# Down products of the first two FFN groups by seven block products instead of eight, with seven residual updates on VectorE

## The chip, the cores and the metric

The kernel runs on the 8 NeuronCores of one Trainium2 chip, one sequence of 2048 tokens and 16 sampled tokens per core, with no traffic between the cores. The time is that of the slowest core, in device microseconds.

## The reference, cut to what matters

Two layers, each with two SwiGLU FFNs around a convolutional mixer, 1024 channels, hidden width 2816. The FFN is what the change touches; there are four.

```python
def swiglu(x, w_gate, w_up, w_down):
    return (jax.nn.silu(x @ w_gate) * (x @ w_up)) @ w_down

for i in range(DEPTH):                                   # DEPTH = 2
    x = x + 0.5 * swiglu(rms_norm(x, ffn1_norm[i]), ffn1_w_gate[i], ffn1_w_up[i], ffn1_w_down[i])
    x = x + mixer_i(rms_norm(x, mix_norm[i]))
    x = x + 0.5 * swiglu(rms_norm(x, ffn2_norm[i]), ffn2_w_gate[i], ffn2_w_up[i], ffn2_w_down[i])
y = rms_norm(x, final_norm)
```

## The kernel before

The residual X (8 blocks of 128 channels by 2064 columns, fp32), the normalised input XN (bf16) and the hidden tile HB (bf16) stay in SBUF. The columns are cut into five tiles, four of 412 and one of 416. The hidden width of 22 blocks goes in three groups of 6, 8 and 8 blocks (`FFN_GROUPS`). For each group the gate and up products of its blocks are computed and gated into HB, and then the down products of these blocks, whose results are added to X at half weight. Down results of the third group end the FFN and are done tile by tile with the next norm (`tiled_final_stage`).

The order of all work is one generator, `Order`, written by hand; each engine walks it and issues its own part, and waits follow from named signals. Weights come in units of 2048 elements per partition (a pair of output blocks, bf16, cast by the load) through a ring of six slots; a `refill` step on GpSimd's queue waits until a unit was read for the last time and loads the unit that is six ahead. PSUM has six banks for products, handed out in turn; a bank is free again when its reader is done.

Most gate and up products already go by seven block products (`seven_products`): two row blocks by two column tiles (a pair of tiles, p = 0 or 1) and the contraction in two halves, in Strassen's manner in the variant that shares sums. It needs four sums of the weights (`weight_sums`, on GpSimd, ahead, in two sets of eight buffers) and four of the input (`column_sum`, on VectorE, once per FFN and pair of tiles). The seven products accumulate in three banks; ScalarE copies a bank to SBUF where a partial result is needed twice (`first_copy`, `second_copy`, `third_copy`), and VectorE adds the copy into another bank (`sum11`, `sum22`, `sum12`, L1395). The fifth tile is done by plain products, and so are the first pair of blocks of each FFN and the whole first group of the first FFN.

The down products of all groups are plain: for each of 8 output blocks m and each of 5 tiles a group of 6 or 8 matmuls into one bank, and one update of X on VectorE (`scalar_tensor_tensor`, L1419: bank times 0.5 plus X). The matmuls of all these stages are issued by one helper at L922.

```python
                for m in range(KC):
                    if m == 4:
                        yield from self.weight_sums(f, j0 + n)
                    for ti in range(NT):
                        yield "down", f, gi, m, ti, self.bank()
```

## Time and profile before

| | |
|---|---|
| median of 3 runs | 2256.21 us (lowest 2254.77) |
| profiled execution, its own time | 2252.91 us |
| its span on the slowest core (core 6) | 2251.4 us |
| spans of the 8 cores | 2248.2 to 2251.4 us, granted clock 0.997 to 0.998 |
| TensorE busy | 2225.0 us (99%), 13578 matmuls |
| VectorE busy | 1226.9 us (54%), 2099 instructions |
| ScalarE busy | 790.3 us (35%) |
| GpSimd busy | 805.0 us (36%), 756 instructions |

The profile is one execution, seen on its slowest core. PE is TensorE, DVE is VectorE, ACT is ScalarE and POOL is GpSimd. A row of the timeline gives the start and the length in us, engine, line, operation, what it writes and reads, how many in a row, and in brackets the idle time before it with what ended it. The records of matmuls overlap each other, so the pace of TensorE is read from the number in a stretch and not from the length of one.

### The profile page before, as it was taken

How to read it: one execution, taken by the hardware profiler on the slowest of the kernel's cores; microseconds unless marked ns; L12 is line 12 of the kernel's file. 1: busy time of each engine (PE TensorE's matmuls, PEld its weight loads, DVE VectorE, ACT ScalarE, POOL GpSimd, SP SyncE). 2: the span in 40 equal slices, each digit the busy share in tenths (PEclk: the TensorE clock that was granted, in tenths of full speed). 3: DMA queues.
4: the chain of work that ended last, by engine and by line, in shares of the span. 5: the costliest groups of instructions: out<-in, count | busy, mean ns of one | idle time of the engine just before them, and what ended most of it. 6: DMA issues, size and time to landing. Idle time of an engine off the chain costs nothing.

```text
span 2251.4 us, 34117 instructions; the slowest of 8 cores (2248.2 to 2251.4 us)
## 1 busy us (share of the span) xinstructions
PE 2225.0 (99%) x13578; PEld 1231.8 (55%) x13578; DVE 1226.9 (54%) x2099; ACT 790.3 (35%) x1492; POOL 805.0 (36%) x756
## 2 busy tenths in 40 slices
PE   8999999999999999999999999999999999999998
PEld 3555555555445555555555555555555555555554
DVE  3365444563578654444565544456655665544446
ACT  4414224442476314214443141344322441330444
POOL 2343043430576343034361332325100552422425
PEclk9999999999999999999999999999999999999999
DMA  9243424257402243323333243331423244333224
GB/s 210 29 57 38 48 29 48 47 71 173 85 2 31 36 57 38 47 29 38 38 46 40 38 49 46 38 38 19 59 38 31 29 52 52 38 38 47 35 32 151
DMA packets 189263, 116.47 MB, mean 52 GB/s; under 512 B 12336, under 2 KB 186576, under 8 KB 189104
## 3 DMA queue, kind: packets, MB, share of 16 engines
q0 software_dynamic: 170048, 90.66, 32.0%
q1 hardware_dynamic: 18512, 22.78, 3.5%
q8 instruction: 107, 1.75, 0.3%
q10 hardware_dynamic: 544, 0.85, 0.1%
q14 instruction: 52, 0.43, 0.1%
HBM read 183.29 MB, written 14.88 MB: 88 GB/s over the span
## 4 chain that ended last, share of the span: by engine, by line
PE 95%; DMA 2%; DVE 1%; POOL 1%; ACT 1%; issue 0%; SPq 0%; DVEq 0%; POOLq 0%; ACTq 0%
PE ps L922 92%; PE ps L1058 2%; DMA arena<-xT 1%; DVE arena L1349 1%; DMA arena<-vb 0%; PE ps L1077 0%; DMA vb<-arena 0%; POOL arena L1607 0%; ACT L1186 0%; POOL arena L1580 0%; DVE arena L1419 0%; DVE arena L1344 0%; ACT arena L1186 0%; SPq L1706 0%; POOL arena L858 0%
## 5 line engine op out<-in xcount | busy, mean ns | idle before, releaser
L922 PE MATMUL ps<-arena 128*128 128x412 bf16 (+1 forms) x12239 | 2141.4, 337 | 3.0 <-DVE arena L1349 2.7
L922 PEld LDWEIGHTS ps<-arena 128*128 128x128 bf16 x12239 | 1192.1, 98 | 952.3 <-DVE arena L1349 7.5
L1225 ACT ACTIVATE arena<-ps 128x412 f32<-128x412 f32 x456 | 234.4, 514 | 669.4 <-PE ps L922 669.4
L1395 DVE TENSOR_TENSOR ps<-arena,ps 128x412 f32<-128x412 f32 x456 | 269.2, 591 | 291.1 <-ACT arena L1225 215.2
L1419 DVE SCALAR_TENSOR_TENSOR arena<-ps,arena 128x412 f32<-128x412 f32 (+1 forms) x479 | 280.5, 587 | 241.0 <-PE ps L922 240.3
L1607 POOL TENSOR_TENSOR arena<-arena 128x412 f32<-128x412 f32 (+3 forms) x222 | 236.3, 1064 | 178.5 <-ACT arena L1161 164.4
L1349 DVE SCALAR_TENSOR_TENSOR arena<-arena,ps 128x412 bf16<-128x412 f32 (+2 forms) x270 | 164.8, 639 | 70.4 <-ACT ps L1190 70.3
L1356 DVE TENSOR_TENSOR arena<-arena,ps 128x416 bf16<-128x416 f32 (+1 forms) x136 | 79.1, 585 | 224.6 <-ACT arena L1215 224.5
L1161 ACT ACTIVATE arena<-arena 128x412 f32<-128x412 f32 (+1 forms) x254 | 135.8, 545 | 177.0 <-DVE arena L1419 115.9
L1571 POOL DMA_DIRECT2D arena<-ffn_w_gate x43 | 38.7, 900 | 444.0 <-PE ps L922 442.4
L1405 DVE TENSOR_TENSOR arena<-arena,ps 128x412 bf16<-128x412 f32 x304 | 176.8, 582 | 24.0 <-ACT arena L1234 0.5
L1234 ACT ACTIVATE arena<-ps 128x412 f32<-128x412 f32 x304 | 147.2, 513 | 82.4 <-DVE ps L1395 82.4
L1215 ACT ACTIVATE arena<-ps 128x416 f32<-128x416 f32 (+1 forms) x136 | 69.9, 516 | 277.3 <-PE ps L922 272.6
L1571 POOL DMA_DIRECT2D arena<-ffn_w_down x48 | 42.2, 881 | 301.7 <-PE ps L922 301.7
L1571 POOL DMA_DIRECT2D arena<-ffn_w_up x43 | 38.1, 886 | 186.4 <-PE ps L922 186.4
L1646 POOL TENSOR_TENSOR arena<-arena 128x512 bf16<-128x512 bf16 x76 | 88.2, 1160 | 26.0 <-DMA arena<-ffn_w_gate 17.4
L1651 POOL TENSOR_TENSOR arena<-arena 128x512 bf16<-128x512 bf16 x76 | 92.3, 1214 | 6.0
L1647 POOL TENSOR_TENSOR arena<-arena 128x512 bf16<-128x512 bf16 x76 | 89.9, 1183 | 0.0
L1649 POOL TENSOR_TENSOR arena<-arena 128x512 bf16<-128x512 bf16 x76 | 89.6, 1179 | 0.0
L1058 PE MATMUL ps<-arena 128*32 128x512 bf16 x1088 | 64.7, 380 | 1.7 <-issue 1.2
L1447 DVE SCALAR_TENSOR_TENSOR arena<-ps,arena 128x412 bf16<-128x412 f32 (+1 forms) x40 | 25.6, 643 | 50.6 <-ACT arena L1242 50.6
L1571 POOL DMA_DIRECT2D arena<-b_w_in x12 | 10.5, 885 | 110.6 <-PE ps L922 110.6
(95 smaller groups left out, 676.6 us busy)
## 6 DMA issues: line engine op xcount, KB each, us to landing
arena<-ffn_w_gate POOLq DMA_DIRECT2D x43, 512.0 KB, 8.2
arena<-ffn_w_up POOLq DMA_DIRECT2D x43, 512.0 KB, 10.0
arena<-ffn_w_down POOLq DMA_DIRECT2D x32, 512.0 KB, 9.5
yT<-arena SPq DMA_DIRECT2D x16, 412.0 KB, 3.3
arena<-ffn_w_down POOLq DMA_DIRECT2D x16, 384.0 KB, 7.6
arena<-a_w_pw POOLq DMA_DIRECT2D x12, 512.0 KB, 14.1
arena<-b_w_in POOLq DMA_DIRECT2D x12, 512.0 KB, 9.2
vb<-arena SPq DMA_DIRECT2D x8, 512.0 KB, 5.7
```

Source lines behind the costliest of these rows:

```text
L922: mm = e.matmul(psum[:, b, 0:w], lhs, rhs, start=(k == 0 and not onto), stop=(k == len(terms) - 1), skip_group_check=onto)
L1058: mm = e.matmul(psum[32 * g:32 * g + 32, b, :], DGW[:, sl * 4 + g, j, :], V4[:, c * 4 + g, VPAD - j:VPAD - j + PW], start=(j == 0), stop=( ...
L1161: e.activation(out=ring[:, 1 + i % nr, 0:w], in_=X[:, m, t0:t0 + w], func=AF.Square)._wait_ge(*must(x_of_norm(n, ti, m))).then_inc(*square ...
L1225: e.activation(out=SQF[:, row, 0:TW], in_=psum[:, ba, 0:TW], func=AF.Copy)._wait_ge(*must(sevened.at(*q, i))).then_inc(*copied.up(*q, n))
L1234: e.activation(out=ST[:, s, 0:TW], in_=psum[:, bg, 0:TW], func=AF.Silu)._wait_ge(*must(ready)).then_inc(*silued.up(f, j + m, ti))
L1349: e.scalar_tensor_tensor(out=dst[:, c, t0:t0 + w], in0=X[:, c, t0:t0 + w], scalar=ccol(NORM_GAIN[n] + c), in1=root_of(n, ti, bank), op0=AL ...
L1395: e.tensor_tensor(out=psum[:, out, 0:TW], in0=SQF[:, row, 0:TW], in1=psum[:, other, 0:TW], op=ALU.add)._wait_ge(*must(ready)).then_inc(*qu ...
L1405: e.tensor_tensor(out=HB[:, jj, t0:t0 + TW], in0=ST[:, s, 0:TW], in1=psum[:, bu, 0:TW], op=ALU.mult)._wait_ge(*must(silued.at(f, j + m, ti ...
L1419: e.scalar_tensor_tensor(out=X[:, m, t0:t0 + w], in0=psum[:, b, 0:w], scalar=0.5, in1=X[:, m, t0:t0 + w], op0=ALU.mult, op1=ALU.add)._wait_ge(
L1571: e.dma_start(out=slot_view(u), in_=unit_source(u)).then_inc(*unit_in[SLOT[u]].up(u))
L1607: e.tensor_tensor(out=out[:, 0:w], in0=other[:, 0:w], in1=mine[:, 0:w], op=ALU.add).then_inc(*added.up(n, ti, m))
L1651: e.tensor_tensor(out=s3, in0=a12, in1=s1, op=ALU.subtract)._wait_ge(*must(weight_summed.at(f, j, kind, 1))).then_inc(*weight_summed.up(f, ...
```

## The change

The down products of the first two groups of each FFN are done by seven block products as well, for the tile pairs p = 0 and 1; the fifth tile stays plain. The third group stays as it was.

A step (`seven_downs`) is a pair of output blocks (mp = 0 to 3) with both tile pairs: 14 products, each 3 matmuls long in the 6-block group and 4 in the 8-block groups. Nothing is copied between banks and nothing is added in PSUM: a bank goes on accumulating after it has been read, and each time it holds something that an output needs, VectorE adds it into X at half weight (`down_add`), 7 updates per tile pair and 14 per step. Products 6, 7 and 4 of a tile pair accumulate onto the bank of product 1 and wait for the update that has read it; product 3 does so on the bank of product 5. Behind each step come the two plain products of the fifth tile with their updates.

The sums that this needs: four sums of the weights of each down unit, on GpSimd, and four sums of HB per group and tile pair, on VectorE (`h_sum`, the first one in place). They share the buffers of the input sums 2 and 4, so those are computed again for the next group, inside the last step of the down stage (mp = 3). Weight sums now have three places of four buffers, given in turn (`next_sums`): each next unit is summed as soon as the place is free, in the middle of a gate and up pass, so its GpSimd work stands ahead of the refills at the end of that pass. The sums on VectorE go through a list, `aside`, of which `spare(n)` issues up to n at fixed points of the program.

```diff
+    def seven_downs(self, f, gi, mp):
+        a0, b0, a1, b1, c0, c1 = [self.banks.popleft() for _ in range(6)]
+        self.banks.extend((b0, b1, c0, a0, c1, a1))
+        banks = (a0, b0, c0), (a1, b1, c1)
+        unit = f, "down", FFN_GROUPS[gi][0], mp
+        last = gi, mp, banks
+        for i, p, after in ((1, 0, "11a"), (1, 1, "11a"), (5, 0, "22c"), (2, 0, "11"), (6, 0, "12a"), (5, 1, "22c"), (2, 1, "11"),
+                            (6, 1, "12a"), (7, 0, "22a"), (3, 0, "12c"), (7, 1, "22a"), (4, 0, "21"), (3, 1, "12c"), (4, 1, "21")):
+            yield from self.seven(i, unit, banks[p], gi, p)
+            yield "down_add", unit, gi, mp, p, banks[p], after
+            if mp == 3:
+                if i == 6:
+                    self.x_sums(f, gi + 1, p, (2,))
+                if i == 4:
+                    self.x_sums(f, gi + 1, p, (4,))
+            if (i, p) in ((6, 1), (3, 0), (4, 0), (4, 1)):
+                yield from self.spare(1)
...
+                    if not last and j + 2 == j0 + n:
+                        self.h_sums(f, gi, 0)
+                    yield from self.seven_products(f, j, 1, release=True)
+                    if not last and j + 2 == j0 + n:
+                        self.h_sums(f, gi, 1)
                 for jj in range(2):
                     item = yield from self.products(f, j + jj, NT - 1)
                     yield from self.gate(item)
...
+                    yield from self.spare(3)
...
-            if gi < len(FFN_GROUPS) - 1:
-                for m in range(KC):
-                    if m == 4:
-                        yield from self.weight_sums(f, j0 + n)
-                    for ti in range(NT):
-                        yield "down", f, gi, m, ti, self.bank()
...
+            if not last:
+                yield from self.spare(8)
+                for mp in range(4):
+                    yield from self.seven_downs(f, gi, mp)
+                    for m in (2 * mp, 2 * mp + 1):
+                        yield "down", f, gi, m, NT - 1, self.bank()
+                        yield from self.spare(1)
+                        if f == 0 and gi == 0 and m < 4:
+                            self.x_sums(0, 0, m // 2, ((3, 1)[m % 2],))
+                    yield from self.next_sums()
+                    yield "refill", (f, "down", j0, mp), ("down", f, gi, 2 * mp + 1, NT - 1)
+                yield from self.spare(8)
...
+                if kind == "down":
+                    r = dict(FFN_GROUPS)[j] // 2
+                    of = HB
+                    summed_at = [None] + [h_summed.at(f, gi, p, t) for t in range(1, 5)]
+                    columns = [None] + [h_sum(p, t, r) for t in range(1, 5)]
+                    ready = {6: [part_added.at(unit, p, "11a")], 7: [part_added.at(unit, p, "12a")],
+                             4: [updated.at(FFN_FIRST_UPDATE[f] + gi, 2 * unit[-1] + 1, 2 * p + 1)], 3: [part_added.at(unit, p, "22c")]}.get(i, [])
...
+                one, two = {1: (HB[:, 0:r, n1], HB[:, 0:r, n0]), 2: (HB[:, r:n, n1], h_sum(p, 1, r)),
+                            3: (HB[:, r:n, n1], HB[:, 0:r, n1]), 4: (HB[:, r:n, n0], h_sum(p, 2, r))}[i]
+                e.tensor_tensor(out=h_sum(p, i, r), in0=one, in1=two, op=ALU.subtract).then_inc(*h_summed.up(f, gi, p, i))
...
+                for x in new(before):
+                    e.wait_ge(*x)
+                e.scalar_tensor_tensor(out=X[:, m, t0:t0 + TW], in0=psum[:, b, 0:TW], scalar=0.5, in1=X[:, m, t0:t0 + TW],
+                                       op0=ALU.mult, op1=ALU.add)._wait_ge(*must(ready)).then_inc(*done[0])
```

VectorE at the end of the last gate and up pass of the second FFN's 6-block group and the start of its down stage, before: sums in PSUM (L1395), gates (L1405, L1356), then the updates of X (L1419).

```order
L1405 TENSOR_TENSOR arena<-arena,ps 128x412
L1395 TENSOR_TENSOR ps<-arena,ps 128x412
L1405 TENSOR_TENSOR arena<-arena,ps 128x412
L1356 TENSOR_TENSOR arena<-arena,ps 128x416 x2
L1419 SCALAR_TENSOR_TENSOR arena<-ps,arena 128x412 x4
```

The same place now: L1540 is the sum in PSUM, L1550 and L1466 are the gates, L1509 is a sum of HB (1236 elements), L1524 the updates after block products.

```order
L1550 TENSOR_TENSOR arena<-arena,ps 128x412
L1509 TENSOR_TENSOR arena<-arena 128x1236
L1466 TENSOR_TENSOR arena<-arena,ps 128x416
L1509 TENSOR_TENSOR arena<-arena 128x1236 x2
L1509 TENSOR_TENSOR arena<-arena 128x3x412
L1466 TENSOR_TENSOR arena<-arena,ps 128x416
L1509 TENSOR_TENSOR arena<-arena 128x1236 x2
L1524 SCALAR_TENSOR_TENSOR arena<-ps,arena 128x412 x14
L1564 SCALAR_TENSOR_TENSOR arena<-ps,arena 128x416 x2
```

Six of the eight sums of HB stand here, five of them behind the gate of the last item but one and ahead of the first update; two more stand earlier in the same pass. In the first FFN's first group all eight stand in one piece ahead of the first update.

VectorE in the last step (mp = 3) of that down stage now; L1488 is an input sum of 1648 elements for the next group. Before, 8 updates of 412 columns and 2 of 416 stood there and no sum.

```order
L1524 SCALAR_TENSOR_TENSOR arena<-ps,arena 128x412 x8
L1488 TENSOR_TENSOR arena<-arena 128x1648
L1524 SCALAR_TENSOR_TENSOR arena<-ps,arena 128x412 x2
L1488 TENSOR_TENSOR arena<-arena 128x1648
L1524 SCALAR_TENSOR_TENSOR arena<-ps,arena 128x412 x2
L1488 TENSOR_TENSOR arena<-arena 128x1648
L1524 SCALAR_TENSOR_TENSOR arena<-ps,arena 128x412 x2
L1488 TENSOR_TENSOR arena<-arena 128x1648
L1564 SCALAR_TENSOR_TENSOR arena<-ps,arena 128x416 x2
```

Four sums now stand between the updates of this step.

GpSimd's queue from the last but one pass to the end of the last pass of the second FFN's 8-block group, before: four operations each for gate and up (L1646 to L1651), then the loads (L1571).

```order
L1649 TENSOR_TENSOR arena<-arena 128x512
L1651 TENSOR_TENSOR arena<-arena 128x512
L1571 DMA arena<-ffn_w_down 128x8x256 [waits produced]
L1571 DMA arena<-ffn_w_down 128x8x256
L1571 DMA arena<-ffn_w_gate 128x8x256 [waits produced]
L1571 DMA arena<-ffn_w_up 128x8x256
```

The same place now, with the sums of two down units (L1791 to L1795, four operations each; their later rows read alike).

```order
L1716 DMA arena<-ffn_w_down 128x8x256 [waits produced]
L1716 DMA arena<-ffn_w_down 128x8x256
L1791 TENSOR_TENSOR arena<-arena 128x512 [waits sevened,unit_in5]
...
L1791 TENSOR_TENSOR arena<-arena 128x512 [waits sevened,unit_in0]
...
L1716 DMA arena<-ffn_w_gate 128x8x256 [waits produced]
```

Between the two pairs of loads stand eight GpSimd operations that wait for products of the last pass and not for its end. Over the program TensorE has 13354 matmuls where it had 13578, VectorE 2383 instructions where it had 2099, GpSimd 884 where it had 756.

## Rows read from the trace of the kernel before

**Rows 1.** The page: busy time, the chain that ended last, two groups of instructions

```profile
PE 2225.0 (99%) x13578; PEld 1231.8 (55%) x13578; DVE 1226.9 (54%) x2099; ACT 790.3 (35%) x1492; POOL 805.0 (36%) x756
...
PE 95%; DMA 2%; DVE 1%; POOL 1%; ACT 1%; issue 0%; SPq 0%; DVEq 0%; POOLq 0%; ACTq 0%
...
L922 PE MATMUL ps<-arena 128*128 128x412 bf16 (+1 forms) x12239 | 2141.4, 337 | 3.0 <-DVE arena L1349 2.7
...
L1349 DVE SCALAR_TENSOR_TENSOR arena<-arena,ps 128x412 bf16<-128x412 f32 (+2 forms) x270 | 164.8, 639 | 70.4 <-ACT ps L1190 70.3
```

**Rows 2.** Who waited for whom, TensorE alone, largest wait of the main line

```profile
PE ps L922 <- DVE arena L1349: 2.7, 10, 0.9
```

**Rows 3.** Windows, second FFN: busy us (count) of PE, PEld, DVE, ACT, POOL, clock, DMA

```profile
792.10:834.00 41.90, 41.90 (x242) 23.40 (x240) 23.78 (x41) 0.12 (x1) 13.48 (x14) 1.00 0.51 63
834.00:935.00 101.00, 101.00 (x580) 56.29 (x578) 50.12 (x88) 42.53 (x88) 33.60 (x32) 1.00 0.30 37
935.00:990.90 55.90, 55.90 (x322) 31.26 (x321) 23.55 (x41) 0.47 (x1) 13.13 (x14) 1.00 0.38 48
```

**Rows 4.** Timeline of VectorE, end of the last pass, 8-block group, second FFN

```profile
926.71 0.58 DVE L1405 TENSOR_TENSOR arena<-arena,ps 128x412 bf16<-128x412 f32 x1
...
931.63 0.59 DVE L1356 TENSOR_TENSOR arena<-arena,ps 128x416 bf16<-128x416 f32 x1 [2.08 <-ACT arena L1215]
...
935.28 0.59 DVE L1419 SCALAR_TENSOR_TENSOR arena<-ps,arena 128x412 f32<-128x412 f32 x1 [0.26 <-PE ps L922]
```

**Rows 5.** Timeline of VectorE, the same place of the 6-block group

```profile
789.04 0.59 DVE L1356 TENSOR_TENSOR arena<-arena,ps 128x416 bf16<-128x416 f32 x1 [2.08 <-ACT arena L1215]
...
793.39 0.59 DVE L1419 SCALAR_TENSOR_TENSOR arena<-ps,arena 128x412 f32<-128x412 f32 x1 [0.45 <-PE ps L922]
```

**Rows 6.** Timeline of VectorE: an input sum alone, and four updates back to back

```profile
117.28 1.01 DVE L1369 TENSOR_TENSOR arena<-arena 128x1648 bf16<-128x1648 bf16 x1
118.20 1.25 DVE L1419 SCALAR_TENSOR_TENSOR arena<-ps,arena 128x412 f32<-128x412 f32 x2
...
140.55 2.06 DVE L1419 SCALAR_TENSOR_TENSOR arena<-ps,arena 128x412 f32<-128x412 f32 x4
```

**Rows 7.** Timeline, an input sum of VectorE beside weight sums of GpSimd

```profile
137.49 1.15 POOL L1647 TENSOR_TENSOR arena<-arena 128x512 bf16<-128x512 bf16 x1
...
138.22 2.41 DVE L1369 TENSOR_TENSOR arena<-arena 128x1648 bf16<-128x1648 bf16 x1
138.61 1.14 POOL L1649 TENSOR_TENSOR arena<-arena 128x512 bf16<-128x512 bf16 x1
139.82 1.81 POOL L1651 TENSOR_TENSOR arena<-arena 128x512 bf16<-128x512 bf16 x1
```

**Rows 8.** One line of input sums, lengths in ns (min/median/max)

```profile
L1369 DVE TENSOR_TENSOR arena<-arena x8: 1008/1077/2408, 117.3 to 1847.1; 128x1648 bf16<-128x1648 bf16 x8
```

**Rows 9.** Timeline of GpSimd, the eight operations of two units, first and last

```profile
860.67 1.18 POOL L1646 TENSOR_TENSOR arena<-arena 128x512 bf16<-128x512 bf16 x1
...
868.70 1.16 POOL L1651 TENSOR_TENSOR arena<-arena 128x512 bf16<-128x512 bf16 x1
```

**Rows 10.** Timeline, TensorE released by VectorE in the first norm

```profile
13.09 4.53 DVE L1349 SCALAR_TENSOR_TENSOR arena<-arena,ps 128x412 bf16<-128x412 f32 x8 [11.76 <-ACT ps L1190]
...
13.79 0.35 PE L922 MATMUL ps<-arena 128*128 128x412 bf16 x1 [0.87 <-DVE arena L1349]
```

**Rows 11.** Windows near the start, columns as in rows 3

```profile
13.40:16.90 3.50, 2.08 (x6) 0.58 (x6) 3.50 (x7) 0.00 (x0) 3.50 (x5) 0.90 1.10 295
16.90:20.30 3.40, 3.34 (x12) 1.39 (x12) 0.71 (x2) 1.41 (x1) 0.50 (x1) 0.60 1.18 256
```

**Rows 12.** First FFN: last gate, first down load, and landing time of such loads

```profile
89.64 1.68 POOL L1571 DMA_DIRECT2D arena<-ffn_w_down  x2 [18.16 <-PE ps L922]
...
112.08 0.59 DVE L1356 TENSOR_TENSOR arena<-arena,ps 128x416 bf16<-128x416 f32 x1 [2.23 <-ACT arena L1215]
...
arena<-ffn_w_down POOLq DMA_DIRECT2D x16, 384.0 KB, 7.6
```

More of the change, by code:

```diff
@@ new lines, in next_sums, with x_sums, h_sums, spare @@
+    def next_sums(self):
+        if self.sums_ahead:
+            unit = self.sums_ahead.popleft()
+            self.sum_place[unit] = self.nsum % 3
+            self.nsum += 1
+            yield "weight_sums", unit, self.sum_place[unit], self.nsum == 3
+    def x_sums(self, f, gi, p, which):
+        for i in which:
+            self.aside.append(("x_sum", f, gi, p, i))
+    def h_sums(self, f, gi, p):
+        for i in (3, 1, 2, 4):
+            self.aside.append(("h_sum", f, gi, p, i))
+    def spare(self, n):
+        for _ in range(n):
+            if self.aside:
+                self.made.add(self.aside[0])
+                yield self.aside.popleft()
@@ new lines, in seven, with seven_products @@
+    def seven(self, i, unit, banks, gi, p):
+        f = unit[0]
+        if i in (1, 5, 6, 7, 4):
+            kind = "h_sum" if unit[1] == "down" else "x_sum"
+            for need in {5: [1], 6: [2], 7: [3], 4: [4]}.get(i, []):
+                assert (kind, f, 0 if kind == "x_sum" and need in (1, 3) else gi, p, need) in self.made
+        yield "seven", i, unit, banks, gi, p, self.sum_place[unit]
+    def seven_products(self, f, j, p, release=False):
+        gi = sum(j >= j0 for j0, _ in FFN_GROUPS) - 1
@@ L366, in seven_products @@
-        yield ("sum22",) + u + key
+        g = "gate", (ga, gb, gc), f, j, p
+        u = "up", (ua, ub, uc), f, j, p
+        ug = (f, "gate", j), (ga, gb, gc), gi, p
+        uu = (f, "up", j), (ua, ub, uc), gi, p
+        key = f, j, p
+        yield from self.seven(1, *ug)
+        yield ("first_copy",) + g
+        yield from self.seven(2, *ug)
+        yield ("sum11",) + g
+        yield from self.seven(1, *uu)
+        yield ("first_copy",) + u
+        yield from self.seven(2, *uu)
+        yield ("sum11",) + u
@@ L1391, in vector @@
                 else:
[L1392 removed]
+                    out, other, ready, mark, n = bc, bc, sevened.at(unit, p, 3), copied.at(*q, 2), 12
                 for x in new(mark):
```

335 lines of the change are left out of this document (193 added, 142 removed).

## The prediction

> **What bounds the kernel now.** I read the page first: TensorE is busy for 2225.0 of 2251.4 us and the chain that ended last is 95% TensorE, 92% of the span on one line, L922, the matmul helper [rows 1]. Then the waits of TensorE: the longest entry of its main line is 2.7 us in ten waits, all near the start [rows 2]. So a matmul taken off the program is worth its full pace, as long as nothing new makes TensorE wait. Then three stretches of the second FFN (f = 1, count from 0): the down stage of its 6-row group, the gate and up stage that follows, and the down stage of its 8-row group [rows 3]. TensorE is busy in all of each, at the full granted clock; VectorE is busy 57%, 50% and 42%, GpSimd 32%, 33% and 23%. The 101.00 us of the middle one hold 580 matmuls: 0.1741 us each.
>
> **What is removed.** A down product of two row tiles by two column tiles took 8 blocks; it takes 7. Per pair of output rows and pair of column tiles, 7 products of 3 matmuls (6-row group) or 4 (8-row group) replace 24 or 32. That is 4 row pairs x 2 tile pairs x (24 - 21) = 24 in the first group and 4 x 2 x (32 - 28) = 32 in the second, 56 per FFN, 224 in all. 224 x 0.1741 = **39.0 us** off the path. The profiled execution took 2252.9 us; the median is 3.3 us above it. All below is summed against 2252.9 and 3.3 is added at the end.
>
> **The updates on VectorE.** Per step (one row pair, both tile pairs) 14 residual updates stand where 8 stood, 24 more per group, 192 in all. One lasts 0.585 us, but four back to back took 2.06 us [rows 6], so the pace is (2.06 - 0.585) / 3 = 0.492 us. TensorE brings a product every 3 x 0.1741 = 0.522 us in the 6-row group and every 0.697 us in the 8-row group. VectorE is 0.03 us faster than TensorE in the first and has room in the second, and each step ends in two products of the last column tile (2.1 us of TensorE, 1.0 of VectorE). The accumulating products must wait until VectorE has read the bank: the shortest distance is two products in between. TensorE went on 0.70 us after the start of the VectorE instruction that it waited for [rows 10], which lasts 0.64 (the group of L1349) [rows 1], so the hand-over is 0.06 and with an update of 0.585 it is 0.64 in all; against a cover of 1.04 us (6-row) that leaves 0.4 us of slack, against 1.39 us 0.7. So in a step without other VectorE work the updates cost **nothing**, but in the 6-row group a VectorE that is 0.4 us late shows at once on TensorE.
>
> The Trainium skill (VectorE: DVE Perf Modes, section The TRN2 errata) gives a PSUM-source operation 120 cycles plus one per element, an estimate of 0.554 us for 412 elements; by that 14 updates would need 7.76 us against TensorE's 7.31 in the 6-row group, and 16 steps would lose up to 7 us. The measured pace decides against it, and the sum does without it.
>
> **The sums inside the last step of a group.** Four input sums of 1648 elements for the next group stand behind updates 8, 10, 12 and 14 of the last step. Alone such a sum moves VectorE by 0.92 us (117.28 to 118.20) [rows 6]. 6-row group, from the end of product 8: update 9 starts at 1.43, its bank is free at 2.08, TensorE arrives at 3 x 0.522 = 1.57: 0.5 us; update 11 starts at 3.34, free at 3.98, TensorE arrives at 3.13: 0.85 us. Together 1.4 us. 8-row group: update 9 in time, update 11 0.5 us late. The first FFN has two more sums in steps 1 and 2: 0.5 us each.
>
> **The sums ahead of a down stage.** Here is the large term. The stage needs four sums of the hidden tile per tile pair. VectorE runs one before product 13 of the last gate and up pass, one behind it, three between the gates of the last two items and two behind the last, then the first update (the order of rows on the change). TensorE needs update 1 for its fifth product. Call T the moment when the down products may start. In the 8-row group of the second FFN the first update started at 935.28, one group of eight after T, so T = 933.87; the gate of the last item but one stands at 931.63, and a gate ahead of product 13 at 926.71 [rows 4]. At the same time GpSimd computes the weight sums of two down units, eight operations from the end of product 12, which is 2 products and 32 matmuls before T: T - 6.96. Eight of them took 9.2 us before (860.67 to 868.70 + 1.16) [rows 9], so they lie right on VectorE's sums. The two engines do not run such operations at once: a sum of VectorE that met GpSimd's took 2.41 us instead of 1.01, across two of GpSimd's, and one of GpSimd's took 1.81 instead of 1.14 [rows 7]; the eight sums of that line range from 1.008 to 2.408 us [rows 8]. If they take turns, seven sums of 0.92 and eight operations of 1.11 are done 15.3 us after T - 6.96; turn by turn with the gates between I get the first update at T + 8.0. Product 5 would start at T + 4 x 0.697 = 2.79 and starts at 8.0 + 0.64: **5.85 us**. Without any meeting the five sums behind 931.63 end at T + 3.4, and the wait is 1.2 us. These are the bounds; I take the upper one, since the rows show meetings wherever both engines had such work.
>
> 6-row group: sums of 1236 elements move VectorE by 0.06 + 0.86 x 3/4 = 0.70 us and GpSimd's 384-element operations by some 0.86 (both estimates, three quarters of the rows). 7 x 0.70 + 8 x 0.86 = 11.8; first update at T + 4.5 with T = 791.30 [rows 5]; product 5 would start at T + 2.09 and starts at T + 5.14: **3.05 us**, 1.0 without meetings. VectorE is then behind by some 0.8 us, which costs 0.3 more at product 11.
>
> First FFN, 6-row group: all eight sums stand in one piece behind the last gate (112.08, then 0.5). 8 x 0.70 = 5.6 us; product 5 waits 5.1 us if alone. The unit of which the third weight sum is made is loaded behind the first weight sums, which wait for a landing of 7.6 us after the load of 89.64 [rows 12]; by that it falls at 113.9 to 117.4, on these sums: up to 4 x 0.86 more. I take **8 us**.
>
> **The sum.** 8-row groups 4 x (5.85 + 0.5) = 25.4; 6-row groups of FFNs 1 to 3: 3 x (3.05 + 0.3 + 1.4) = 14.3; of FFN 0: 8 + 0.3 + 1.0 + 1.4 = 10.7. Together 50.4 us of new waits against 39.0.
>
> **The clock.** The granted clock was 0.60 from 16.90 to 20.30 after a stretch, 13.40 to 16.90, in which TensorE ran six matmuls [rows 11], that is 1.2 GHz for most of it. At half clock 3.4 us of matmuls lose 1.7 us. Five of the eight stages begin with a wait of over 5 us. Bounds: no fall, and eight falls, 14 us. I take two falls, 3.4 us. The Trainium skill (TensorE: Matmul & The Clock Gate, section HAM oscillation) lets waits between groups of matmuls drop the clock again and again; by that rule all eight stages would pay, and the time would be 10 us above mine.
>
> **What costs nothing.** GpSimd gains 32 weight sums of four operations: 16 x 4.6 + 16 x 3.4, 128 us on an engine busy 36%. On its queue the loads of weights stand behind the weight sums; at worst a load goes out 9 us later. A landing takes 8 to 10 us and the ring is six units deep, that is over 20 us ahead, so I cost it at nothing; if that cover is gone a late unit stalls TensorE by the rest. The sums of the normalised input in the first gate and up passes fall in VectorE idle stretches of 2.06 us (like the one before 931.63), nothing.
>
> **Forecast.** 2252.9 - 39.0 + 50.4 + 3.4 = 2267.7; plus 3.3 is **2271 us**, own range 2257 to 2286.
>
> **Rivals.** (A) *The engines hardly meet, and the saving stays.* The waits are then 4 x 1.7 + 3 x 2.7 + 7.8 = 22.7 us, no fall of the clock: 2252.9 - 16.3 + 3.3 = 2240. For it: the median of the eight sums of one line is 1.077 us [rows 8], since half of them met nothing; against: GpSimd's eight operations begin with the same product that frees VectorE's sums. (B) *VectorE becomes the bound of the 6-row down stages, and the kernel is slower.* Place: the 14 updates of a step, on one X tile after another, several of which wait for an update of VectorE itself. It decides from a pace of 0.522 us per update. If each were taken at its whole duration plus the 0.06 us of a hand-over, 0.645, a step needs 9.03 us against 7.31: 1.7 x 16 steps = 27.5 us more, 2298. Against: the four in 2.06 us. (C) *All stages lose clock, GpSimd goes first at each meeting.* Then 10 us of clock and 1 to 2 us per stage more: 2290. (D) *The change does not shorten TensorE's queue, or a weight unit comes late*: the order shows 224 matmuls fewer, so only the second remains; three late units of 9 us would give 2298.
>
> **How the numbers follow.** Forecast 0.50; A, or between A and the forecast, 0.29; B 0.07; C 0.11; D 0.03. From 2243 to 2292 leaves out some of A, all of B above 2292 and D, under 0.2 together. A measurement can tell about 2% of this kernel from no change, that is under 2211 or over 2301. Faster by that needs more than the 39 us that are there: 0.01. Slower: the upper part of B, C and D, 0.05.
>
> **What would show it.** L922 with 224 fewer matmuls; new waits of TensorE for the line of the seven updates, longest 5 to 8 us, one at product 5 of each of eight down stages and small ones in each last step; no waits in the steps between; VectorE sums of the hidden tile up to 2.4 us long with GpSimd's operations stretched beside them; a granted clock under 1 behind the long waits. The prediction is wrong if the sums stay near 1.0 us (then A), if the middle steps of the 6-row groups stretch beyond 9.4 us (then B), or if TensorE waits for a load.

## The result and the profile after

The changed kernel took 2289.32 us in the median, against 2256.21 us for the kernel before; the ratio is 1.0141, 95% interval [1.0121, 1.0161]. That is 32 us slower: under the 2% line of the chances, but the interval excludes 1, and it is more than twice the 15 us that I forecast. Medians here are over all executions, and the ratios leave out those in which the cores of one die ran several per cent longer at a lower clock. The profiled execution took 2289.32 us; its slowest core has a span of 2287.8 us, and all eight lie between 2283.1 and 2287.8 us at a granted clock of 0.987 to 0.989. Before, the clock was 0.997 or 0.998 on every core.

The page after: busy times, the chain that ended last, and the matmul helper (L1013 now), the seven updates (L1524) and the sums of the hidden tile (L1509). These answer to [rows 1].

```profile
PE 2211.6 (97%) x13354; PEld 1213.4 (53%) x13354; DVE 1430.7 (63%) x2383; ACT 790.8 (35%) x1492; POOL 970.7 (42%) x884
...
PE 88%; DVE 6%; DMA 2%; issue 2%; ACT 1%; POOL 1%; SPq 0%; DVEq 0%; POOLq 0%
...
L1013 PE MATMUL ps<-arena 128*128 128x412 bf16 (+1 forms) x12015 | 2126.2, 339 | 52.6 <-DVE arena L1524 43.9
...
L1524 DVE SCALAR_TENSOR_TENSOR arena<-ps,arena 128x412 f32<-128x412 f32 x448 | 246.8, 584 | 30.4 <-PE ps L1013 11.6
...
L1509 DVE TENSOR_TENSOR arena<-arena 128x1236 bf16<-128x1236 bf16 (+1 forms) x64 | 85.7, 1349 | 2.1
```

TensorE has 224 matmuls fewer, yet its busy time fell by only 13.4 us instead of 39. Idle time before the helper rose from 3.0 to 52.6 us. Fewer matmuls at a longer mean (339 ns against 337) is the first sign of the clock: 12,015 records are 2 ns longer.

Who waited for whom, TensorE alone. It answers to [rows 2].

```profile
PE ps L1013 <- DVE arena L1524: 43.9, 24, 5.5
...
PE ps L1013 <- DVE arena L1509: 4.9, 1, 4.9
PE ps L1013 <- DVE arena L1459: 3.1, 12, 0.9
```

The first two are new, 48.8 us in 25 waits. Where they stand, by the timeline of TensorE: the first FFN's first down stage, then the head and the last step of the 6-row stage of the second FFN, then the head and last step of its 8-row stage.

```profile
120.79 2.22 PE L1013 MATMUL ps<-arena 128*128 128x412 bf16 x6 [4.91 <-DVE arena L1509]
126.97 11.32 PE L1013 MATMUL ps<-arena 128*128 128x412 bf16 x54 [3.96 <-DVE arena L1524]
...
817.98 32.46 PE L1013 MATMUL ps<-arena 128*128 128x412 bf16 x183 [3.13 <-DVE arena L1524]
850.97 1.22 PE L1013 MATMUL ps<-arena 128*128 128x412 bf16 x6 [0.53 <-DVE arena L1524]
852.89 7.34 PE L1013 MATMUL ps<-arena 128*128 128x412 bf16 x41 [0.69 <-DVE arena L1524]
...
964.70 47.07 PE L1013 MATMUL ps<-arena 128*128 128x412 bf16 x252 [5.50 <-DVE arena L1524]
1012.12 3.16 PE L1013 MATMUL ps<-arena 128*128 128x412 bf16 x17 [0.35 <-DVE arena L1524]
```

Between the waits nothing stops TensorE: 183 and 252 matmuls in one piece, which are the middle steps. The third and fourth FFN repeat 3.13, 5.50 and 0.34.

What VectorE and GpSimd do ahead of the wait of 5.50 us (timeline of the slowest core; L1466 are gates, L1791 to L1795 weight sums). The last gate but one and the first update answer to [rows 4].

```profile
954.64 0.58 DVE L1466 TENSOR_TENSOR arena<-arena,ps 128x416 bf16<-128x416 f32 x1
955.14 5.24 DVE L1509 TENSOR_TENSOR arena<-arena 128x1648 bf16<-128x1648 bf16 x3
955.70 1.92 POOL L1791 TENSOR_TENSOR arena<-arena 128x512 bf16<-128x512 bf16 x1
957.59 1.92 POOL L1792 TENSOR_TENSOR arena<-arena 128x512 bf16<-128x512 bf16 x1
959.47 1.92 POOL L1793 TENSOR_TENSOR arena<-arena 128x512 bf16<-128x512 bf16 x1
960.31 0.57 DVE L1466 TENSOR_TENSOR arena<-arena,ps 128x416 bf16<-128x416 f32 x1
960.80 3.34 DVE L1509 TENSOR_TENSOR arena<-arena 128x1648 bf16<-128x1648 bf16 x2
961.47 1.80 POOL L1795 TENSOR_TENSOR arena<-arena 128x512 bf16<-128x512 bf16 x1
...
964.07 2.06 DVE L1524 SCALAR_TENSOR_TENSOR arena<-ps,arena 128x412 f32<-128x412 f32 x4
```

Three sums that need 3.06 us alone last 5.24, and each weight sum 1.92 instead of 1.15: the two engines take turns, one operation each. The last gate stands behind them, 5.67 us after the one before it; then two more sums, then the first update.

Windows around that wait, columns as in [rows 3]: up to the last block before it, the wait, and what follows.

```profile
955.00:959.10 4.10, 4.10 (x25) 2.15 (x22) 4.00 (x4) 0.52 (x1) 4.10 (x3) 1.00 0.00 0
959.10:964.70 5.60, 0.10 (x2) 0.01 (x1) 5.50 (x6) 0.00 (x0) 5.52 (x5) 0.88 0.00 0
964.70:970.10 5.40, 5.40 (x16) 2.37 (x17) 3.18 (x6) 0.00 (x0) 0.31 (x1) 0.50 1.27 161
970.10:976.00 5.90, 5.90 (x35) 3.27 (x34) 4.14 (x8) 0.00 (x0) 1.96 (x2) 0.99 0.23 31
```

This is the step that I mis-sized. In the 5.40 us behind the wait TensorE is busy all the time, at a granted clock of 0.50, the lower of its two levels, and completes 16 matmuls where 5.40 / 0.1741 = 31 fit. Fifteen are lost, 2.6 us, on top of the wait; the busy column alone would never show it.

### The profile page after: what moved, and what is told of

Read it like the earlier page. It is cut to its first block, busy times and chain, and to the rows that moved or that the text cites. A ratio compares the mean times of both kernels' runs of the same rounds, so it can differ in the third digit from the quotient of the medians.

```text
span 2287.8 us, 34485 instructions; the slowest of 8 cores (2283.1 to 2287.8 us)
## 1 busy us (share of the span) xinstructions
PE 2211.6 (97%) x13354; PEld 1213.4 (53%) x13354; DVE 1430.7 (63%) x2383; ACT 790.8 (35%) x1492; POOL 970.7 (42%) x884
## 4 chain that ended last, share of the span: by engine, by line
PE 88%; DVE 6%; DMA 2%; issue 2%; ACT 1%; POOL 1%; SPq 0%; DVEq 0%; POOLq 0%
PE ps L1013 86%; DVE arena L1509 3%; PE ps L1168 2%; DMA arena<-xT 1%; DVE arena L1524 1%; DVE ps L1540 1%; DVE arena L1550 1%; DMA arena<-vb 0%; DVE arena L1459 0%; PE ps L1187 0%; DMA vb<-arena 0%; DVE arena L1488 0%; POOL arena L1725 0%; ACT arena L1335 0%; POOL arena L1752 0%
## 5 line engine op out<-in xcount | busy, mean ns | idle before, releaser
L1013 PE MATMUL ps<-arena 128*128 128x412 bf16 (+1 forms) x12015 | 2126.2, 339 | 52.6 <-DVE arena L1524 43.9
L1013 PEld LDWEIGHTS ps<-arena 128*128 128x128 bf16 x12015 | 1172.8, 98 | 1005.5 <-DVE arena L1524 58.7
L1540 DVE TENSOR_TENSOR ps<-arena,ps 128x412 f32<-128x412 f32 x456 | 269.3, 591 | 278.1 <-ACT arena L1335 204.3
L1791 POOL TENSOR_TENSOR arena<-arena 128x512 bf16<-128x512 bf16 (+1 forms) x108 | 126.7, 1173 | 713.9 <-PE ps L1013 693.7
L1524 DVE SCALAR_TENSOR_TENSOR arena<-ps,arena 128x412 f32<-128x412 f32 x448 | 246.8, 584 | 30.4 <-PE ps L1013 11.6
L1466 DVE TENSOR_TENSOR arena<-arena,ps 128x416 bf16<-128x416 f32 (+1 forms) x136 | 79.0, 584 | 196.6 <-ACT arena L1325 196.6
L1550 DVE TENSOR_TENSOR arena<-arena,ps 128x412 bf16<-128x412 f32 x304 | 176.8, 582 | 24.4 <-DVE ps L1540 0.5
L1564 DVE SCALAR_TENSOR_TENSOR arena<-ps,arena 128x412 f32<-128x412 f32 (+1 forms) x223 | 129.6, 585 | 80.2 <-PE ps L1013 79.9
L1792 POOL TENSOR_TENSOR arena<-arena 128x512 bf16<-128x512 bf16 (+1 forms) x108 | 136.8, 1267 | 0.0
L1795 POOL TENSOR_TENSOR arena<-arena 128x512 bf16<-128x512 bf16 (+1 forms) x108 | 133.0, 1231 | 8.5
L1793 POOL TENSOR_TENSOR arena<-arena 128x512 bf16<-128x512 bf16 (+1 forms) x108 | 132.4, 1226 | 0.0
L1509 DVE TENSOR_TENSOR arena<-arena 128x1236 bf16<-128x1236 bf16 (+1 forms) x64 | 85.7, 1349 | 2.1
L1488 DVE TENSOR_TENSOR arena<-arena 128x1648 bf16<-128x1648 bf16 x60 | 72.3, 1206 | 0.0
L1716 POOL DMA_DIRECT2D arena<-ffn_w_gate x43 | 39.4, 915 | 55.5 <-PE ps L1013 55.5
## 6 DMA issues: line engine op xcount, KB each, us to landing
arena<-a_w_pw POOLq DMA_DIRECT2D x12, 512.0 KB, 13.6
```

The lines of the kernel that those rows point to most:

```text
L1013: mm = e.matmul(psum[:, b, 0:w], lhs, rhs, start=(k == 0 and not onto), stop=(k == len(terms) - 1), skip_group_check=onto)
L1509: e.tensor_tensor(out=h_sum(p, i, r), in0=one, in1=two, op=ALU.subtract).then_inc(*h_summed.up(f, gi, p, i))
L1524: e.scalar_tensor_tensor(out=X[:, m, t0:t0 + TW], in0=psum[:, b, 0:TW], scalar=0.5, in1=X[:, m, t0:t0 + TW], op0=ALU.mult, op1=ALU.add)._w ...
L1540: e.tensor_tensor(out=psum[:, out, 0:TW], in0=SQF[:, row, 0:TW], in1=psum[:, other, 0:TW], op=ALU.add)._wait_ge(*must(ready)).then_inc(*qu ...
L1550: e.tensor_tensor(out=HB[:, jj, t0:t0 + TW], in0=ST[:, s, 0:TW], in1=psum[:, bu, 0:TW], op=ALU.mult)._wait_ge(*must(silued.at(f, j + m, ti ...
L1792: e.tensor_tensor(out=s2, in0=a11, in1=a21, op=ALU.subtract).then_inc(*weight_summed.up(unit, 2))
```

## The experiments

All runs are read by one sum: what the matmuls left out save, the new waits as the trace lists them, and 0.17 us for each. The 0.17 us are an estimate: a matmul's record (0.35 us for a single one, [rows 10]) ends 0.17 us later than its pace of 0.1741 us, so a wait costs about that much more than its row. What is left over stands beside the clock's own reading, (1 - clock) x span against the 5.6 us of the kernel before, which counts all time at the lower level, inside waits too. "Measured" is the ratio less 1, times 2254; its interval is 2 to 6 us to either side. "Left over" takes in what the clock costs and whatever else the sum lacks.

```
kernel              measured   saving  waits (n)      0.17 n  left over  by the clock
changed             +31.8      -39.0   48.8 (25)       4.3    17.7       22 (0.988)
idle matmuls        +18.9      -39.0   9.5 (17)+39.7   2.9     5.8        0 (0.998)
late weight sums    +14.7      -39.0   36.8 (25)       4.3    12.6       12 (0.992)
6-row plain         +13.5      -22.3   23.4 (8)        1.4    11.0       12 (0.992)
no hidden sums      -24.6      -39.0    8.6 (16)       2.7     3.1        1 (0.997)
late + plain first   +4.3      -39.0   31.8 (26)       4.4     7.1        8 (0.994)
four moves          -13.1      -39.0   14.6 (10)       1.7     9.6        6 (0.995)
behind five blocks  -25.5      -39.0    9.4 (8)        1.4     2.7        1 (0.997)
before + 4 x 7.24   +39.4       0      29.0 (4)        0.7     9.7       17 (0.990)
before + 4 x 3.9    +25.2       0      15.6 (4)        0.7     8.9        8 (0.994)
before + 4 x 1.9     +7.7       0       7.6 (4)        0.7    -0.6       -1 (0.998)
```

**No sums of the hidden tile.** Is the saving real, and are the sums the cause of the long waits? This kernel leaves the sums out, so that part of its result is missing; all products and updates are there.

```diff
-                    columns = [None] + [h_sum(p, t, r) for t in range(1, 5)]
+                    columns = [None] + [HB[:, 0:r, n1]] * 4
```

> Changed kernel without the eight sums of the hidden tile: products 5, 6, 7 and 4 read the hidden tile itself (this part of the result is left out). All matmuls, updates and weight sums are there. Theory C with M: no wait at the head of the down stages (40 us less) and no fall of the clock behind it (22 us less), what stays are the waits in the last steps, 9 us: 2289 - 62 = 2227 (2222 to 2232). Rival P (slower pace of the block products): the waits go but not the rest, 2249.

2229.55 us, ratio 0.9891 [0.9875, 0.9906]. As expected. TensorE's waits for the updates:

```profile
PE ps L1012 <- DVE arena L1523: 8.6, 16, 0.7
```

So seven products and seven updates do save their 39 us less small waits. The 448 updates hardly cost TensorE anything; the updates as a bound (rival B) are out.

**Only the 8-row groups by block products.** The 6-row stages are plain again (the diff's core; the sums for them go too).

```diff
+            if gi == 0:
+                for m in range(KC):
+                    for ti in range(NT):
+                        yield "down", f, gi, m, ti, self.bank()
+            elif not last:
```

> One part undone: the down products of the 6-row group of each FFN plain again, those of the 8-row group by seven products. 96 matmuls more, 16.7 us. Gone with them are the waits of these four stages, 25.5 us together, and the clock that falls behind them, some 8 us (most of it in the first FFN). Theory C: 2289 + 16.7 - 25.5 - 8 = 2272 (2268 to 2276). If the clock cost nothing, 2280; if the 6-row groups had been a gain, over 2289.

2268.43 us, ratio 1.006 [1.0039, 1.0082], at the lower end of the expectation. The waits are four of 5.5 and four of 0.34, as in the changed kernel. With 22.3 us saved and 24.8 of waits and hand-overs it should be 2.5 us slower, and is 13.5. The 11.0 us left over would be 2.75 for each of the four sites, near the 2.6 of the windows above. On the slowest core half of TensorE's busy time at the lower level comes to 8.7 us behind the four heads, 2.2 each, and to 3.0 at one place in the mixer. A price for each wait fits, with part of the rest elsewhere.

**Idle matmuls in the waits.** The direct question to the clock: the same waits, but TensorE isn't idle in them. 228 matmuls into a statistics bank, sized to each wait, stand ahead of the products that wait.

```diff
+            if mp == 0 and p == 0 and i in (5, 6):
+                yield from self.fill(((27, 23), (0, 18), (0, 31))[0 if (f, gi) == (0, 0) else 1 + gi][0 if i == 5 else 1])
             yield from self.seven(i, unit, banks[p], gi, p)
```

> Changed kernel with idle matmuls (ones by ones, into a bank that nobody reads) put ahead of the down product that waits: 31 ahead of product 5 in the 8-row groups, 18 in the 6-row groups, 27 and 23 ahead of products 3 and 5 in the first FFN. They fill the measured waits of 5.5, 3.1, 4.9 and 4.0 us, so the sums of VectorE and GpSimd stay where they are and the work is as late as before. Theory C (the waits cost what they last, 49 us, and besides that the clock falls behind them, some 22 us on the slowest core): granted clock back to 0.997, time 2264 to 2270 us. Rival P (the block products themselves run at a slower pace, because they go on in a bank that was read or read sums from new places): clock may rise, time stays within 3 us of 2289. Rival W (the rest of the 36 us is longer waits elsewhere): also near 2289.

The two fastest runs are 2273.3 and 2273.6 us, ratio 1.0084 [1.0062, 1.0106]. More work on the engine that bounds the kernel made it faster than the changed kernel: by 16 us against the median of 2289.3, by 13 us by the two ratios, whose intervals leave 6 to 20. I had expected 19 to 25. The place of the 5.50 us wait, by the timeline and a window behind it:

```profile
952.62 5.62 PE L1062 MATMUL ps<-arena 128*128 128x412 bf16 x31
958.29 4.02 PE L1019 MATMUL ps<-arena 128*128 128x412 bf16 x22
```

```profile
958.30:963.70 5.40, 5.40 (x31) 3.01 (x32) 4.96 (x10) 0.00 (x0) 0.29 (x1) 1.00 0.87 107
```

31 matmuls in 5.40 us at clock 1.00, against 16 at 0.50. Waits, fill and hand-overs are 52.1 us here and 53.1 in the changed kernel, so nearly all of these 13 to 16 us are what the clock cost. The traces say it in a second way. Half of the time in which TensorE is busy at the lower level, outside the first 30 us, is 15.4 to 19.7 us on the eight cores of the changed kernel (17 in the middle), nothing on all eight before, and nothing on six of eight with the idle matmuls (1.7 and 3.0 on the others). In the kernel with idle matmuls 5.8 us over the sum are left, with next to no loss of clock to put them down to; they are not placed.

**Two weight sums later.** Are the long sums a matter of GpSimd? The last two weight sums of the next stage go behind the last loads.

```diff
-                    yield from self.seven_products(f, j, 1, release=True)
+                    yield from self.seven_products(f, j, 1, release=last or j + 2 < j0 + n)
...
+                    if not last and j + 2 == j0 + n:
+                        yield from self.next_sums()
+                        yield from self.next_sums()
```

> Changed kernel with the two weight sums of down units that GpSimd computes in the last gate and up pass of a group moved behind the loads at the end of that pass, so that they no longer lie beside VectorE's sums of the hidden tile. Theory M (the waits at the head of a down stage are the two engines taking turns): wait of product 5 falls from 5.5 to 1.2 to 2.5 us in the 8-row groups and from 3.1 to 1.0 to 2.0 in the 6-row groups, sums of 0.7 and 1.0 us, fewer falls of the clock, first FFN unchanged: 2289 - 4 x (3.5 + 2.6) - 3 x 2 = 2259, between 2254 and 2266. Rival V (VectorE is late by its own work, whatever GpSimd does): waits stay above 4 us, time 2280 or more.

2270.14 us, ratio 1.0065 [1.0049, 1.0081]: 17 us better than the changed kernel by the two ratios, and 4 us above the expected range. The sums of the hidden tile, the weight sums, and TensorE's wait:

```profile
946.32 3.06 DVE L1512 TENSOR_TENSOR arena<-arena 128x1648 bf16<-128x1648 bf16 x3
...
949.79 3.35 DVE L1512 TENSOR_TENSOR arena<-arena 128x1648 bf16<-128x1648 bf16 x2
...
950.34 1.92 POOL L1794 TENSOR_TENSOR arena<-arena 128x512 bf16<-128x512 bf16 x1
...
953.70 45.69 PE L1016 MATMUL ps<-arena 128*128 128x412 bf16 x252 [2.87 <-DVE arena L1527]
```

Three sums without GpSimd take 3.06 us instead of 5.24; the last two still meet it. The wait falls from 5.50 to 2.87 (3.12 in the first FFN) and in the 6-row groups from 3.13 to 2.54, each above the range that I expected and well under the 4 us of rival V. The Trainium skill (SBUF — State Buffer, section Who interferes with whom) names an exclusive lock on the port pair that VectorE and GpSimd share; the trace agrees, with 1.92 us turns where they meet and single lengths where they don't.

**Waits put into the kernel before.** Memsets of an unused PSUM bank, one waiting for the other, hold the first down product of each 8-row group: the wait without the change.

```diff
+                    if gi == 1 and m == 0:
+                        yield "hold", f
...
+                        e.memset(psum[:, 7, 0:512], 0.0)._wait_ge(*must(held.at(f, k - 1))).then_inc(*held.up(f, k))
```

> The kernel before, with nine memsets of an unused PSUM bank on VectorE, each waiting for the one before it, ahead of the first down product of each 8-row group (four places), and the first down product waits for the last of them. It is the wait of the changed kernel without its products, updates and sums. Nine memsets of some 0.6 us make a wait of 5 to 6 us. Theory (a wait of this length costs its length and a fall of the granted clock to half behind it, 2.6 to 3.4 us of TensorE work): 4 x (5.5 + 2.6 to 3.4) = 32 to 36 us more, about 2290, clock 0.99. Rival (the fall of the clock needs something else of the changed kernel): 4 x 5.5 = 22 us more, about 2277, clock 0.997.

> The kernel before with four memsets ahead of the first down product of each 8-row group: four waits of 7.24 - 5 x 0.67 = 3.9 us. Theory (one stretch of 3.4 us at half clock behind each, 10 matmuls fewer in it, 1.7 us, and nothing more): 4 x (3.9 + 0.17 + 1.7) = 23.1 us more, 2277.4. Rival (a longer fall, as behind the 5.50 us waits of the changed kernel, or behind 7.24 us, where the two stretches of 3.4 us that follow lacked 8.5 and 3.5 matmuls): 4 x (3.9 + 0.17 + 2.1 to 2.6) = 25 to 27 us more, 2280.

> The kernel before with one memset instead of nine ahead of the first down product of each 8-row group. With nine the four waits were 7.24 us each, and a memset more is 0.67 us, so this makes four waits of 1.9 us. Theory (the clock falls behind such a wait too, as behind the 1.98 us of the version with plain products first): 4 x (1.9 + 0.17 + 1.3) = 13.5 us more, 2268. Rival (no fall behind a wait this short): 4 x 2.07 = 8.3 us more, 2262.6 us, with the clock of the kernel before.

With nine memsets the waits came out at 7.24 us, longer than I had meant, and the time at ratio 1.0175 [1.0158, 1.0192]: 39.4 us for 29.7 of waits and hand-overs, 2.4 more for each; the interval, 35.6 to 43.3 us, leaves out the rival. With four memsets 3.91 us, 1.0112 [1.009, 1.0134]: 25.2 us for 16.3, 2.2 more for each: the lower end of the rival's 25 to 27, and the theory's 23.1 lies inside the interval too. With one 1.91 us, 1.0034 [1.002, 1.0049]: 7.7 us for 8.3, nothing more; the rival was right, and on none of the eight cores did the clock fall behind one of the four waits. Windows behind the second of the four waits, first of 7.24, then of 3.91, then of 1.91 us:

```profile
950.00:953.40 3.40, 3.40 (x11) 1.47 (x12) 0.46 (x1) 0.00 (x0) 0.00 (x0) 0.50 1.34 180
953.40:956.80 3.40, 3.40 (x16) 1.74 (x15) 0.72 (x2) 0.00 (x0) 0.00 (x0) 0.74 0.09 13
```

```profile
942.17:945.57 3.40, 3.40 (x11) 1.47 (x12) 0.46 (x1) 0.00 (x0) 0.00 (x0) 0.50 1.41 187
945.57:948.97 3.40, 3.40 (x14) 1.66 (x13) 0.72 (x2) 0.00 (x0) 0.00 (x0) 0.63 0.55 70
```

```profile
938.30:941.70 3.40, 3.40 (x20) 1.94 (x21) 1.01 (x2) 0.00 (x0) 0.37 (x1) 1.00 0.73 85
```

No growth with the wait shows: 2.2 us behind 3.91, 2.4 behind 7.24 (each known to about 1 us by the intervals), 1.6 to 2.7 behind the 5.50 of the changed kernel. It is a price per wait, and it is there without the block products.

**Plain products first.** Now the cover. Late weight sums, and in the first step of each stage the two plain products of the last column tile ahead of the block products, so that TensorE has work while VectorE sums.

```diff
+                    if mp == 0:
+                        for m in (0, 1):
+                            yield "down", f, gi, m, NT - 1, self.bank()
                     yield from self.seven_downs(f, gi, mp)
```

> Only moves (1) and (2) of the run before it in this list: late weight sums, and the two plain products of the last column tile first in each down stage. The sums of the first FFN in one piece, and the input sums in the last steps, stay as in the changed kernel. Theory: the heads of the down stages of FFNs 1 to 3 and of the 8-row group of FFN 0 lose their waits and their clock; left are some 8 us at the first stage with its clock of 5 us and the small waits of the last steps, 9 us by the trace of the changed kernel: 2236 to 2243 us, ratio about 0.993. Rival (the clock falls behind waits below 1 us as well): 2250 or more.

2260.40 us, ratio 1.0019 [1.0008, 1.003]. By the ratio it is 15 us above the range that I expected. The time is one that the rival allows, but it is not short waits that cost it. The list of waits names the reason:

```profile
PE ps L1020 <- DVE arena L1473: 13.2, 8, 2.0
PE ps L1020 <- DVE arena L1571: 10.6, 3, 7.5
...
PE ps L1020 <- DVE arena L1531: 8.0, 15, 0.7
```

L1473 is the gate. L1571 is the update of the plain products, which stands behind the sums: 7.49 us at the first stage, whose sums are still in one piece, and 1.5 at two of the 6-row stages. The other waits for the sums at the heads are gone, but the last column tile needs the last gate, which comes some 2 us behind the last gate and up product; block products of the other tiles don't need it. I had exchanged one wait for another at all eight stages.

**Four moves.** The same, with the first FFN's sums spread over its last items and no input sums between the updates of a last step.

> The changed kernel with four moves and nothing left out: (1) the last two weight sums of a down stage behind the loads of the next units, as in the run with late weight sums; (2) in the first step of each down stage the two plain products of the last column tile stand ahead of the block products, so that TensorE has 6 or 8 matmuls more of work while VectorE sums the hidden tile; (3) in the first FFN the eight sums of the hidden tile are spread over the last items; (4) in the last step of a down stage no input sums stand between the updates. Theory (the loss is 39 us saved minus waits of 48.8, their hand-overs of some 4 and a clock term of 12 to 20): with the waits nearly gone the clock term goes too and the saving is left: 2216 to 2224 us, ratio 0.983 to 0.986, clock 0.996 or more on all cores, waits for VectorE under 8 us in all. Rival (the block products cost something of their own outside the waits): 2230 or more. Rival (the moved sums only meet other work): waits for VectorE stay over 15 us, time 2235 to 2250.

2238.73 us, ratio 0.9942 [0.9917, 0.9967]: better than before, and 15 us short of my expectation. The waits for the gate are there as in the run above (13.2 us in eight). The third rival's time fits, and its waits nearly (14.6 us), but they are waits for the gate and not for moved sums. The profiled execution took 2266.01 us, and with it the ratio is 0.001 higher than it would be without; the windows are from its core 2, whose span is 2235.5 us. They stand behind the four waits of 1.98 us, then behind one of 1.34:

```profile
254.97:258.40 3.43, 3.42 (x20) 1.95 (x21) 3.33 (x3) 0.00 (x0) 3.42 (x3) 1.00 0.99 108
...
929.00:932.40 3.40, 3.40 (x12) 1.52 (x13) 3.30 (x3) 0.00 (x0) 3.39 (x3) 0.56 1.14 139
...
1359.30:1362.70 3.40, 3.40 (x11) 1.50 (x12) 3.30 (x3) 0.00 (x0) 3.39 (x3) 0.53 1.20 144
2013.80:2017.20 3.40, 3.40 (x14) 1.57 (x15) 3.30 (x3) 0.00 (x0) 3.39 (x3) 0.65 0.67 71
...
788.00:791.40 3.40, 3.40 (x19) 1.73 (x20) 3.30 (x4) 0.00 (x0) 3.39 (x4) 1.00 0.89 106
```

The clock fell behind three of these four waits of 1.98 us, on core 3 of the same execution behind none of its four, and in the kernel before it fell behind none of the waits of 1.91 us. Near 2 us it went either way; 1.34 us left it alone.

**Plain products behind five block products.** The cover moves to where it is needed: blocks 1, 1, 5, 2, 5, then the two plain products, then the rest.

```diff
+        if mp == 0:
+            order[4:6] = order[5], order[4]
+        for i, p, after in order:
+            if mp == 0 and (i, p) == (6, 0):
+                for m in (0, 1):
+                    yield "down", f, gi, m, NT - 1, 6 + m
```

> The version with the four moves, with one thing changed: the two plain products of the last column tile stand behind five block products (1, 1, 5, 2, 5) of the first step, in two banks that only statistics use elsewhere, instead of ahead of them. In the version with the plain products first TensorE waited 1.32 to 1.98 us at all eight down stages, 13.2 us in all, for the gate of the last item, which the last column tile needs and the block products don't; behind the waits of 1.98 us the granted clock was 0.56 for 3.4 us. Theory: the five block products (2.6 us in the 6-row groups, 3.5 in the 8-row groups) cover that gate, and with the plain ones behind them 4.7 and 5.6 us stand ahead of the product that needs the first update, which was free 4.7 and 5.7 us behind the last gate and up product. The eight waits go with their hand-overs, 13.2 + 1.4, and the clock term behind the four longer ones, 4 x 1.3: 2238.7 - 19.8 = 2219 us (2214 to 2226), ratio about 0.984. Rival (the sums of VectorE and GpSimd are then late for the accumulating products): waits of 1 us or more for the updates at the eight stages, 2228 or more.

2227.55 us, ratio 0.9887 [0.9871, 0.9903]: 1.1% faster than the kernel before and, by the two ratios, 2.5% faster than the changed one, with every product and sum in it. It missed the upper end of its expectation by 1.5 us, and lies just under the 2228 of the rival. The first line is the waits that are left, the others where they stand in the second FFN:

```profile
PE ps L1022 <- DVE arena L1533: 9.4, 8, 1.7
```

```profile
794.77 140.74 PE L1022 MATMUL ps<-arena 128*128 128x412 bf16 x804 [1.72 <-DVE arena L1533]
936.24 23.93 PE L1022 MATMUL ps<-arena 128*128 128x412 bf16 x136 [0.73 <-DVE arena L1533]
```

```profile
793.15 1.07 DVE L1573 SCALAR_TENSOR_TENSOR arena<-ps,arena 128x416 f32<-128x416 f32 x2
...
794.14 5.09 DVE L1533 SCALAR_TENSOR_TENSOR arena<-ps,arena 128x412 f32<-128x412 f32 x10
```

No wait for a gate. 1.72 us in a 6-row and 0.73 in an 8-row stage are left, for the sixth update (in the 6-row stage the first of the ten from 794.14), which stands on VectorE behind the two updates of the plain products (793.15). To that extent the rival had it. All cores are at 0.996 to 0.998.

## Why the prediction was wrong

**The saving**: right. Without the sums of the hidden tile the kernel is 25 us faster, where 39.0 us less 11.3 us of waits and hand-overs give 28.

**The updates at no cost in the middle steps**: right from the second FFN on. There is no wait in them; the run of 183 matmuls takes 32.46 us, 0.4 us in all above the pace. In the first FFN four input sums stand among them, where the prediction had two, and four waits of 0.31 to 0.72 us make 2.3 us, against 1.0. The measured pace of VectorE in the profile before decided rightly against the other estimate that stands there, 0.554 us an update.

**The last steps**: 0.53 and 0.69 us in the 6-row groups where the prediction had 0.5 and 0.85, 0.34 where it had 0.5.

**The heads**: 5.50 us against 5.85, 3.13 against 3.05 and 0.3, 4.91 + 3.96 = 8.9 against 8. The upper bound, engines that take turns, was the right choice: they met at every stage. All waits together: 48.8 us against 50.4.

**The hand-overs of the new waits**: left out. 25 x 0.17 = 4.3 us. The prediction priced a hand-over for the updates but took each wait at what its row would show.

**The clock**: this is the term that failed. I took "two falls, 3.4 us", with 14 as the bound. The idle matmuls in the waits give 13 to 16 us, the sum leaves 17.7, and half of TensorE's busy time at the lower level is 17 us on a middling core. Two things were wrong in it. The number of falls: I had five waits of over 5 us before me and took two falls without a reason from the rows. On the slowest core the clock fell at all five of these places, and it fell behind waits of 3.13 us too, in the third and fourth FFN, though not in the second (18 matmuls in the first 3.3 us behind it, at clock 1.00; the first row below). The price of a fall: 1.7 us was half of one stretch as long as that of [rows 11]; behind 5.50 us it was 2.6. Windows behind that wait, behind the first FFN's head and three more, and last one in the mixer:

```profile
817.98:821.40 3.42, 3.31 (x18) 1.67 (x18) 3.42 (x8) 0.00 (x0) 0.00 (x0) 1.00 1.35 175
...
126.97:131.00 4.03, 4.03 (x14) 1.88 (x15) 3.11 (x7) 0.00 (x0) 0.00 (x0) 0.56 0.00 0
...
278.71:284.50 5.79, 5.79 (x19) 2.60 (x20) 3.35 (x7) 0.00 (x0) 0.31 (x1) 0.54 0.92 98
...
1256.73:1260.20 3.47, 3.47 (x11) 1.62 (x12) 2.78 (x6) 0.00 (x0) 0.00 (x0) 0.52 1.31 172
...
2069.26:2075.00 5.74, 5.74 (x24) 2.79 (x25) 4.15 (x8) 0.00 (x0) 0.32 (x1) 0.70 1.27 163
...
618.60:622.00 3.40, 3.40 (x36) 1.36 (x32) 0.66 (x2) 0.14 (x2) 1.29 (x1) 0.50 0.02 5
```

Read as above, 9, 14, 9 and 9 matmuls are missing in the four rows in the middle. With 15 in each of the other two 8-row heads, 1 and 7 in the other two 6-row ones, it is 79, 13.8 us. Not in it are about 6 between the two waits of the first head, 1 us (6 matmuls in 2.22 us), and two stretches on this core that stand behind no head: one early in the first FFN and the one of the last row, behind a wait of 2.06 us for a transfer in the mixer, about 1.7 us each. The second comes on top of that wait, and this is the slowest core. The Trainium skill (TensorE: Matmul & The Clock Gate, section HAM oscillation) lets waits between groups of matmuls drop the clock again and again. The trace agrees for seven of the eight heads on the slowest core, so I should have given this rule the likelier place; even the 13.6 us that it makes with my own two falls (3.4 and 10 more) were too little.

**No wait for a load**: right, on the slowest core the matmul helper waits for none.

**The sum**: 2256.2 - 39.0 + 48.8 + 4.3 = 2270.3, and with 17 us of clock 2287, where the ratio gives 2288. That this sum without the clock is near the forecast of 2271 is chance: the forecast had 3.4 us of clock in it, no hand-overs, and 1.6 us too much of waits. It fell 17 us short: some 14 by the clock, 4.3 by the hand-overs, less the 1.6. Rival C gave 2290 and was near the time, with 13.6 us of clock in all and 1 to 2 us more per stage; the clock was larger and the stages' waits were not. So its number was better than its parts.

## What to carry to other kernels

On an engine that bounds a kernel, a new wait has three prices: its length, the hand-over, and what the clock loses behind it; here a wait of 4 to 7 us cost 2.2 to 2.7 us more in most places, with no growth seen, and waits of 1.34 and 1.91 us nothing. So cover waits with work that needs nothing late (order the products by what they depend on, the ones of the last tile last), and keep apart the operations of two side engines that take turns. Count matmuls per microsecond behind each wait: the busy column reads full at half clock.

## What the runs showed of the hardware

- VectorE's additions of two SBUF tiles and GpSimd's took turns operation by operation: three of 1.01 us lasted 5.24 beside GpSimd, 3.06 without; GpSimd's 1.15 became 1.92.
- The fall of the clock near its edge isn't a matter of the wait alone: 1.98 us of idle TensorE lowered it at 929.0 us (0.56 over the next 3.40 us) and not at 255.0 us of the same core; and 3.13 us lowered it in two of three equal places on the slowest core. The place where it stayed up (a run of 183 matmuls in 32.46 us) does so on five of the eight cores; on the other three the same run takes 33.7 to 33.8 us.
- TensorE can be made faster by giving it useless work: 228 idle matmuls took 13 us (by the ratios) to 16 us (by the medians) off the changed kernel.
